# Pairing the weight loads of the middle expert batches in a two-layer mixer and MoE trunk

**Trace summary.** How to read it: one execution, slowest core, us unless ns; L and a number is a source line. 1 busy time by engine, 2 the same in 40 slices (tenths; PEclk the granted TensorE clock), 3 DMA queues, 4 the chain that set the end, 5 groups by cost and what they waited for, 6 DMA issues and landing times.

```text
span 1160.4 us, 13937 instructions
## 1 busy us (share of the span) xinstructions
PE 868.4 (75%) x6212; PEld 450.5 (39%) x6212; DVE 218.9 (19%) x480; ACT 125.7 (11%) x324; POOL 23.6 (2%) x38
## 2 busy tenths in 40 slices
PE   6999996966665656478999798896666767666555
PEld 5868454322121212245667445443222323232212
DVE  3743331110011000011117443200101010000001
ACT  1312010000000001001102422000000000000002
POOL 1000000100000000000003000000000000000000
PEclk9999999997888887889999999999798888897888
DMA  9962689999999999999998327999999999999995
GB/s 359 429 254 89 247 333 430 425 428 428 428 428 428 426 429 428 428 426 428 426 426 382 145 73 295 408 428 427 427 429 426 428 427 427 428 426 429 425 428 245
DMA packets 32991, 441.63 MB, mean 381 GB/s; under 512 B 5024, under 2 KB 5152, under 8 KB 6176
## 3 DMA queue, kind: packets, MB, share of 16 engines
q1 hardware_dynamic: 32624, 440.13, 90.3%
q10 hardware_dynamic: 304, 0.56, 0.1%
HBM read 439.63 MB, written 1.05 MB: 380 GB/s over the span
## 4 chain that ended last, share of the span: by engine, by line
issue 39%; PE 34%; DMA 24%; DVE 2%; ACT 1%; SPq 0%; POOLq 0%; POOL 0%; DVEq 0%
DMA ring<-in_moe_slots 23%; PE bank L825 5%; PE bank L996 5%; PE bank L920 4%; PE bank L967 3%; PE bank L1048 3%; PE bank L981 2%; PE bank L777 1%; PE bank L953 1%; PE bank L1236 1%; PE bank L1181 1%; PE bank L836 1%; PE bank L1176 1%; PE bank L1042 1%; PE bank L1192 1%
## 5 line engine op out<-in xcount | busy, mean ns | idle before, releaser
L996 PE MATMUL bank<-ring,arena 128*32 128x512 f32 x2016 | 291.0, 713 | 167.6 <-DMA ring<-in_moe_slots 156.3
L996 PEld LDWEIGHTS bank<-ring,arena 128*32 128x32 f32 x2016 | 62.0, 120 | 353.9 <-DMA ring<-in_moe_slots 212.8
L967 PE MATMUL bank<-ring,arena 128*32 128x256 f32 x1280 | 83.2, 407 | 23.3 <-DMA ring<-in_moe_slots 19.1
L1896 DVE TENSOR_TENSOR arena<-bank,cols 128x512 f32<-128x512 f32 x32 | 22.1, 692 | 332.4 <-PE bank L953 332.4
L953 PEld LDWEIGHTS bank<-arena,xs 128*128 128x128 f32 x512 | 62.0, 198 | 33.7 <-issue 33.4
L981 PE MATMUL bank<-arena 128*128 128x256 f32 x256 | 71.2, 407 | 0.0
L953 PE MATMUL bank<-arena,xs 128*128 128x128 f32 x512 | 67.6, 287 | 2.1 <-DVE arena L1909 1.2
L967 PE MATMUL bank<-ring,hx 128*32 128x256 f32 x640 | 47.4, 449 | 28.8 <-DMA ring<-in_moe_slots 27.4
L967 PEld LDWEIGHTS bank<-ring,arena 128*32 128x32 f32 x1280 | 40.6, 116 | 63.0 <-DMA ring<-in_moe_slots 25.1
L1404 ACT ACTIVATE arena<-bank 128x512 f32<-128x512 f32 x16 | 9.6, 597 | 511.4 <-PE bank L996 511.4
L825 PE MATMUL bank<-hx,ring 128*128 128x256 f32 x256 | 56.6, 380 | 0.0
(11 more groups left out here) (258 smaller groups left out, 626.1 us busy)
## 6 DMA issues: line engine op xcount, KB each, us to landing
ring<-in_moe_slots SPq DMA_DIRECT2D x186, 2048.0 KB, 40.5
ring<-in_mixer_slots SPq DMA_DIRECT2D x15, 2048.0 KB, 22.0
arena<-in_moe_slots SPq DMA_DIRECT2D x4, 2048.0 KB, 10.1
hx<-in_moe_slots SPq DMA_DIRECT2D x2, 2048.0 KB, 7.8
ring<-in_mixer_slots SPq DMA_DIRECT2D x2, 1024.0 KB, 8.8
xs<-in_x_turned SPq DMA_DIRECT2D x2, 512.0 KB, 4.7
hx<-in_x SPq DMA_DIRECT2D x2, 512.0 KB, 8.3
out<-xs SPq DMA_DIRECT2D x2, 512.0 KB, 3.1
```

The source lines that it names most:

```text
L967: ins = pe.matmul(y[e * CAP:(e + 1) * CAP, 0:QUARTER], turned[:, f, e * CAP:(e + 1) * CAP], w[:, e, f, :], start=(f == 0), stop=(f == FT - ...
L996: ins = pe.matmul(hy[half][e * CAP:(e + 1) * CAP, :], xg[buf][:, n, e * CAP:(e + 1) * CAP], slot_e(step)[:, e, half * HALF:(half + 1) * HALF],
L1896: dve.tensor_tensor(xg[buf][:, part * GH:(part + 1) * GH, :], gather_ps[part][:, :].rearrange("p (k c) -> p k c", k=GH), cols[:, at:at + G ...
```

**Timings so far.**

| | before |
|---|---|
| median of 3 executions | 1163.73 us (1162.05 to 1164.23) |
| profiled execution: its time | 1162.12 us |
| profiled execution: span | 1160.4 us |
| PE busy | 868.4 us, 75% |
| DVE busy | 218.9 us, 19% |
| bytes moved by DMA | 441.63 MB, mean 381 GB/s |
| PE idle before L996, ended by a load into the ring | 156.3 us |

**Task.**

```python
def hierarchical_moe(xn, w_group, b_group, w_expert, b_expert, w_up, w_down):
    # group_logits -> top-1 group (g_idx, g_weight); e_logits -> top-2 experts inside that group
    ...
    gates = jnp.sum(jax.nn.one_hot(expert_id, N_EXPERTS, dtype=f32) * top_w[..., None], axis=1)
    y = jnp.zeros((B * S, D), f32)
    for e in range(N_EXPERTS):                       # 32 experts
        h = t @ w_up[e]                              # [256, 1024] @ [1024, 1024]
        h = jax.nn.silu(h[:, :EXPERT_FF]) * h[:, EXPERT_FF:]
        y = y + gates[:, e:e + 1] * (h @ w_down[e])  # [256, 512] @ [512, 1024]
```

**Modification.** Two consecutive steps of one batch (16 KB per partition each) may be loaded by one transfer, 32 KB per partition, into two neighbouring slots of the ring. `doubled` says which steps may start a pair: in layer 0 up steps from the middle of batch 2 to batch 7, in layer 1 all steps of batches 2 to 5. A pair is made only where two neighbours are among the three slots with the oldest users; the transfer waits for the later of the two users, and both steps wait on the semaphore of the first slot. For this the expert weights lie in memory with two steps of a partition side by side, so a step that is still loaded singly reads 16 KB rows that are 32 KB apart. The dense path's loads are split to fit the new layout.

```diff
+def doubled(step):
+
+    layer, n = divmod(step, LAYER_STEPS)
+    first = NB - DEFER[layer]
+    n -= MIX_STEPS
+    if n < 2 * MOE_STEPS or n >= NB * MOE_STEPS - 2 * MOE_STEPS * layer:
+        return False
+    if n < first * MOE_STEPS:
+        return n % 2 == 0
+    n -= first * MOE_STEPS
+    return n < DEFER[layer] * KT and n % 2 == 0
+
+
 def places_of_steps():
 
-    user, turns, place, before = [None] * SLOTS, [0] * SLOTS, {}, {}
-    for step in load_order():
+    user, turns, place, before, doubles = [None] * SLOTS, [0] * SLOTS, {}, {}, []
+    order = list(load_order())
+    n = 0
+    while n < len(order):
+        step = order[n]
+        n += 1
         if is_extra(step):
             continue
-        n = min(range(SLOTS), key=lambda s: -1 if user[s] is None else user[s])
-        place[step], before[step] = (n, turns[n]), user[n]
-        user[n] = step
-        turns[n] += 1
-    return place, before
-
-
-PLACE, USER = places_of_steps()
+        ages = [-1 if u is None else u for u in user]
+        a = min(range(SLOTS), key=lambda s: ages[s])
+        double = doubled(step)
+        if double:
+            oldest = sorted(range(SLOTS), key=lambda s: ages[s])[:3]
+            pairs = [s for s in oldest if s + 1 in oldest]
+            double = bool(pairs)
+            if double:
+                a = min(pairs, key=lambda s: ages[s] + ages[s + 1])
+        turns[a] += 1
+        steps = (step, step + 1) if double else (step,)
+        last = max([user[a + m] for m in range(len(steps)) if user[a + m] is not None], default=None)
+        for m, s in enumerate(steps):
+            place[s], before[s] = (a + m, a, turns[a] - 1), last
+            user[a + m] = s
+        if double:
+            doubles.append(step)
+            n += 1
+    return place, before, doubles
+
+
+PLACE, USER, DOUBLES = places_of_steps()
...
-            return slot_loaded[PLACE[step][0]]
+            return slot_loaded[PLACE[step][1]]
...
-                eng.wait_ge(loaded(step), 16 * (PLACE[step][1] + 1))
+                eng.wait_ge(loaded(step), 16 * (PLACE[step][2] + 1))
...
             def load(step):
 
                 layer, n = divmod(step, LAYER_STEPS)
+                if step - 1 in DOUBLES:
+                    return
...
                     b, n = SOURCE[step]
-                    sp.dma_start(slot(step), moe_slots[layer, b, n]).then_inc(loaded(step), 16)
+                    if step in DOUBLES:
+                        at = PLACE[step][0]
+                        sp.dma_start(ring[:, at:at + 2, :], moe_slots[layer, b, n // 2]).then_inc(loaded(step), 16)
+                    else:
+                        sp.dma_start(slot(step), moe_slots[layer, b, n // 2, :, n % 2, :]).then_inc(loaded(step), 16)
...
-        "moe_slots": np.concatenate(moe, axis=2),
+        "moe_slots": np.concatenate(moe, axis=2).reshape(LAYERS, NB, MOE_STEPS // 2, 2, P, SLOT)
+                       .transpose(0, 1, 2, 4, 3, 5),
```

More of the change, by code:

```diff
@@ L631, in load @@
                     b, n = SOURCE[step]
-                    sp.dma_start(slot(step), moe_slots[layer, b, n]).then_inc(loaded(step), 16)
-            def dense_expert(layer, b, j):
[L635 to L639, removed]
+                    if step in DOUBLES:
[3 more added lines that the diff above has]
+                        sp.dma_start(slot(step), moe_slots[layer, b, n // 2, :, n % 2, :]).then_inc(loaded(step), 16)
+            def dense_expert(layer, b, j):
+                for a in range(2):
+                    w = moe_slots[layer, bass.ds(b, 1), :, :, a, j * D:(j + 1) * D].rearrange("b k p n -> p (b k) n")
+                    up = ring[:, 0:2, :].rearrange("p r (k a n) -> p a (r k) n", k=2, a=2)
+                    down = ring[:, 2, :].rearrange("p (q a n) -> p a q n", q=2, a=2)
+                    sp.dma_start(up[:, a, :, :], w[:, 0:4, :]).then_inc(dense_load[layer], 16)
+                    sp.dma_start(down[:, a, :, :], w[:, 4:6, :]).then_inc(dense_load[layer], 16)
             def dense(layer):
@@ L1130, in dense @@
                     with pe.Fori(0, NE) as e:
-                        pe.wait_ge(dense_load[layer], e * 32 + 32)
+                        pe.wait_ge(dense_load[layer], e * 64 + 64)
                         for f in range(FT):
```

**Estimate beforehand.** The prediction took the rate of the expert loads' bytes through full DMA engines as the bound; 3 us from faster paired bytes, put at 3.3 us and reaching the end, gave 1160.4 us, range 1157.0 to 1164.5.

**Effect.** Change in run time: -0.2%.

| | before | with pairs |
|---|---|---|
| median, 22 executions each | 1163.62 us | 1161.62 us |
| lowest to highest | 1161.68 to 1166.46 us | 1159.52 to 1163.07 us |
| ratio | | 0.998, 95% interval 0.9974 to 0.9986 |
| profiled execution: time, span | 1162.12, 1160.4 us | 1161.59, 1159.9 us |
| mean granted clock of TensorE in the profiled execution | 0.915 | 0.895 |

A forecast was written before the change was run, and what follows sets the result against it.

The forecast's parts named there:

- What bounds the kernel: Middle stretches of both layers: DMA engines busy without a gap at 427 GB/s, so only the rate of bytes counts.
- What hides: Paired loads: first step up to 4.91 us later and two slots freed together, hidden with some three pairs still queued.
- The strongest counter-case: Single loads reading 16 KB rows 32 KB apart lose 1%, pairing gives nothing: end at 1168.7 us; slower had chance 0.12.
- The size of the gain at the stream: Paired loads of both layers: 193 MB take 449 us at 430 GB/s instead of 452, 3 us less; put at 3.3.
- that the gain reaches the end: PE waits for a load at 545.03 us in layer 0 and nearly to the end in layer 1; 3.3 us kept.
- the band of 0.2%: Whole kernel: time within 0.2% of before, chance 0.31.
- faster: Whole kernel: faster than before by more than 0.2%, chance 0.57.

**Why the prediction was right in direction and too large in size.**

**The main cause.** The kernel is 2.0 us faster (1163.62 to 1161.62 us, ratio 0.9974 to 0.9986) because a row of 32 KB occupies a DMA engine for less time (1216 ns) than two of 16 KB (1226 ns), in stretches where all 16 engines are busy without a gap. With the 44 pairs kept but each row cut back to 16 KB, the kernel took 1163.66 us (0.9986 to 1.0009 of before): the gain was gone. With no pairs and twice as many rows of 8 KB it took 1176.97 us, 13 us more than before.

**What bounds the kernel: right.** The prediction read from the chain of waits and from the 427 GB/s that the rate at which bytes arrive (the stream) sets the time in the expert batches, and that issue, latency and TensorE do not. PE worked 6.7 us more between 180 and 450 us with pairs, at a granted clock of 0.83 instead of 0.87, and the stream there was no slower for it (428 GB/s), but for one stop at 205 us that is told below.

**What hides: right.** The prediction held that a pair's first step arriving late, and two slots coming free together, would be hidden by the queue. The pairs with rows cut back to 16 KB have both, and their stream ran level with before from 216 to 1120 us.

**The strongest counter-case: did not happen.** It was that single loads, now reading rows 32 KB apart, lose 1%. With the new layout and no pair at all the kernel took 1163.92 us (0.9984 to 1.0005 of before), and a 16 KB row 614 ns against 613.

**The size of the gain at the stream: nearly right, by luck.** The prediction said that no row shows the rate of 32 KB rows, and took 3 us from the highest 40-slice figure of the stream, 430 GB/s, then put 3.3 without a further reason. In the two traces of the changed kernel the same number of bytes came 1.8 and 1.6 us earlier over the pairs of layer 0, measured against the trace of before, and 1.6 us over those of layer 1: some 3.3 us in all. The trace of before does hold a price. Its records of single packets have 309 ns for a row of 8 KB and 611 to 613 for one of 16 KB, a time that grows by 302 to 304 ns for every 8 KB and has 5 to 7 ns on top; at 7 ns for each longer row and 9 ns for each dropped completion the sum is 2.9 us. With the 10 ns that the records of the changed kernel give it is 3.9 us.

The Trainium skill (DMA: Bandwidth & Descriptors, Bandwidth, Measured) derives about 10.5 ns a packet from a transfer of 4 KB issued from GpSimd. The loads here are issued from SyncE, and the 8 to 13 ns that a longer row saves by the records are near that figure. The Trainium skill (DMA: Bandwidth & Descriptors, Specifications) puts the fabric's ceiling at 435 GB/s. The trace agrees: the 603 ns that the second 16 KB of a long row add (1216 less 613) come to 435 GB/s over 16 engines.

**The step that failed: that the gain reaches the end.** Of some 3.3 us gained in the stream the median shows 2.0, which is 0.17%: inside the band of 0.2% to which the prediction gave 0.31, not in the "faster" that it held likelier. The prediction followed the waits for loads and left out the stretches between, in which TensorE sets the time and its clock changes from one execution to the next. In the first trace of the changed kernel the clock fell to half at 182.0 us for 6.8 us, with the first expert batch on the path, and one group of 64 matmuls took 6.04 us instead of 3.66. The stream then stood at 298 GB/s from 205 to 210 us, and 1.7 us were lost before the first pair was even issued (at 218.26 us). The likely link, which no run tests by itself, is that slots came free later; a second trace of the same kernel had no such fall and no such stop. In layer 1's mixer the clock fell at 649.6 us in the first and 649.3 us in the second trace. In the second, six matmuls of one line took 1.65 us instead of 0.94, and a lead of 1.18 us at 629 us was a lag of 0.34 at 719 us. With pairs in layer 0 alone the lead went the same way, from 1.59 us ahead to 0.09 behind. With pairs in layer 1 alone there is no lead to lose there, and the kernel took 1161.88 us, 2.0 us less than the kernel before beside it.

What decides whether the clock falls in the mixer is not settled. Three of three traces with pairs of 32 KB rows in layer 0 show it, and one of the five others. The kernel with the same pairs in 16 KB rows does not show it; nor does the one with the new layout and no pairs, which came to that mixer 1.2 us ahead and left it 1.0 us ahead, so coming early is not enough to bring the fall. With pairs in layer 0 alone the median still fell to 1162.34 us (0.9974 to 0.9995), and a second set of executions of the changed kernel came to 1161.08 us (0.9963 to 0.9991). The fastest of all executions with pairs is 1158.67 us, the fastest of before 1161.68, 3.0 us apart, close to the whole gain of the stream. That the rest of the median is lost to such falls of the clock is what the traces suggest and not shown: the trace of before was itself 1.5 us faster than its median, so the traces account for the 0.5 us between them and not for the 2.0 us of the medians, and how often each fall comes was not measured.

**What to carry to other kernels.**

Where the DMA engines are full, price a change of row length from the packet durations of the trace you have: here a row costs its bytes and about 10 ns, some 1.6% at 16 KB, and longer rows can give back no more than that. Treat it as a rough price, since it is a small difference of large durations. Pairing loads in a deep ring need not cost anything; the test of the cause is to keep the pairs and cut the rows. Follow a lead of a microsecond or two along the byte stream, stage by stage: the stretches where TensorE sets the time can take it back.

**What the runs showed of the hardware that was not expected.**

A fall of TensorE's clock from 2.4 to 1.2 GHz is worth as much as the whole change when it meets work on the path: 6.8 us at half clock in the first expert batch of layer 0 cost 2.4 us on one group of 64 matmuls (6.04 us instead of 3.66), and 1.7 us of the byte stream were lost behind it. Ahead of that fall PE had waited about 2 us, for DVE; ahead of the one at 649 us it had waited 2.59 us for DVE, as it had in traces where the clock stayed up.

The stream priced a row alike in both directions. With rows of 8 KB it fell behind by 75 ns for each load of 2048 KB, 9 ns for each 16 KB row that was cut in two; with rows of 32 KB it came ahead by 8 to 9 ns for each two rows made one. The durations of single rows gave more: 13 ns in the first case (two of 313 ns against one of 613), about 10 in the second. With the 13 ns the slow-down of 13 us would have been 18 us or more.
